# A hybrid mLSTM and forgetting-attention layer on eight cores: two blocks of 128 tokens half a sequence apart in place of 256 neighbouring tokens per core

### Which function is being tuned?

```python
SEQ, D_MODEL, M_HEADS, M_DH, F_HEADS, F_DH, Q_BLOCK = 2048, 1024, 4, 128, 8, 64, 128

h = rms_norm(x, norm_g) * (1 + scale) + shift          # (1, 2048, 1024)
u = h @ w_in                                           # mLSTM q,k,v,o,z,i,f; FoX q,k,v,z,f
qk = silu(causal_conv4(concat([m_q, m_k])))            # depthwise, over tokens
h_m = mlstm_chunkwise(mq, mk, mv, ig, lf)              # C_t = f_t C_{t-1} + exp(ig_t) v_t k_t^T
h_m = sigmoid(m_o) * h_m
y_m = head_layer_norm(h_m) * silu(m_z)

fq, fk = rms_norm(f_q), rms_norm(f_k)                  # per head
F = cumsum(logsigmoid(f_f))
logits[t, s] = fq_t . fk_s / sqrt(d) + F_t - F_s       # where s <= t, else -inf
h_f = softmax(logits) @ f_v
y_f = h_f * silu(f_z)
out = x + gate * (concat([y_m, y_f]) @ w_out)
```

### What was edited?

A core owns block `core` and block `core + 8` of the sixteen blocks of 128 tokens. The sequence is turned so that the first block stands at the end of the first half of the keys and the second at the end of the second half.

- Attention: the first block's queries make scores, exponentials and transposes for 1,024 keys and no longer for 2,048. A head has 6 score blocks (8 before) and 6 steps of four transposes (8 before): four steps hold two key tiles for both blocks, two steps hold four key tiles for the second block alone, with value products of 128 columns instead of 256. Every score block is 512 wide; the bias of the first block's last key block is a copy made on GpSimd.
- mLSTM: the state before the second block is the state before the first times a decay (`steps`), plus the sum of the seven tiles between, so there are two accumulation banks, two state sums, and 15 tiles of state where there were 14. The scores inside the blocks are two squares of 128 (before: 256 and 128 columns).
- The rows of the own tokens (`w_inter`, `g_max`) are loaded in two transfers each, with runs of 128 elements where there were runs of 256.
- Stage one: the gate chain has some more short operations, masks go by half rows, the own tiles read two ranges of tokens, and the convolution mends starts of blocks at 128 tokens in the first half only.

```diff
-    GROUPS = [min(4, PRE_T - 4 * g) for g in range((PRE_T + 3) // 4)]
+    GROUPS = [range(0, 4), range(4, 7), range(7, 11), range(11, 15)]
-    STEPS = TT // 2
+    TILES_AT = [[(r, t) for t in (2 * i, 2 * i + 1) for r in range(OT)] for i in range(SPAN_T // 2)]
+    TILES_AT += [[(1, SPAN_T + 4 * i + j) for j in range(4)] for i in range(2)]
+    STEPS = len(TILES_AT)
-    S_BLOCKS = [(r, c) for r in range(OT) for c in range(TB)]
+    BLOCKS = [HALF_SEQ * (r + 1) // NB for r in range(OT)]
+    S_BLOCKS = [(r, c) for r in range(OT) for c in range(BLOCKS[r])]
-    BESIDE = [(0, 1), (2,), (3,), (4,), (5,), (6,), (7,), ()]
-    EXPONENTIALS_AT = {3: (0, 0), 4: (0, 1), STEPS - 1: (1, 0)}
+    BESIDE = [(0, 1), (2,), (3,), (4,), (5,), ()]
+    EXPONENTIALS_AT = {2: 0, STEPS - 1: 1}
...
-        def own_rows(name):
-            return scratch[name].rearrange("(h c) t -> h c t", c=CORES)[0:M_HEADS, CORES - 1, :].unsqueeze(0).broadcast_to(
-                [P, M_HEADS, OWN])
+        def load_own_rows(name, row):
+            by_head = scratch[name].rearrange("(h c) t -> h c t", c=CORES)
+            for r in range(OT):
+                src = by_head[0:M_HEADS, CORES // OT * (r + 1) - 1, OWN - P:]
+                sp.dma_start(row[:, :, r * P:(r + 1) * P], src.unsqueeze(0).broadcast_to([P, M_HEADS, P])).then_inc(rows_landed, 16)
...
-                    ins = pe.matmul(ps[:, STATE_BANK + m % 2, 0:V_ROW], part[:, at % 2, j, :], vaug[m % 2][:, t, :],
-                                    start=(t == 0 and part is kw_hi), stop=(t == PRE_T - 1 and part is kw_lo))
+                    ins = pe.matmul(ps[:, STATE_BANK + r, 0:V_ROW], part[:, at % 2, j, :], vaug[m % 2][:, t, :],
+                                    start=(t == first and part is kw_hi), stop=(t == last and part is kw_lo))
...
-            for j in range(2):
-                kt = 2 * i + j
+            width = OWN if i < SPAN_T // 2 else P
+            for j in range(2 * OWN // width):
+                kt = TILES_AT[i][j * width // P][1]
                 for part in (pt_hi, pt_lo):
-                    ins = pe.matmul(ps[:, O_BANK + u % 2, 0:OWN], vf[n % 2][:, kt, h, :], part[:, (STEPS * u + i) % PT_RING, j * OWN:(j + 1) * OWN],
+                    ins = pe.matmul(ps[:, O_BANK + u % 2, OWN - width:OWN], vf[n % 2][:, kt, h, :],
+                                    part[:, (STEPS * u + i) % PT_RING, j * width:(j + 1) * width],
                                     start=(kt == 0 and part is pt_hi), stop=(kt == TT - 1 and part is pt_lo))
...
-            dve.wait_ge(c_half, m + 1)
-            dve.tensor_add(csum[:, :], ps[:, STATE_BANK + m % 2, HALF:V_ROW], chalf[:, :]).then_inc(c_sum, 1)
+            dve.wait_ge(c_half, OT * m + 1)
+            dve.tensor_add(csum[:, 0, :], ps[:, STATE_BANK, HALF:V_ROW], chalf[:, 0, :]).then_inc(c_sum, 1)
+            dve.wait_ge(c_half, OT * (m + 1))
+            dve.tensor_add(crest[:, :], ps[:, STATE_BANK + 1, HALF:V_ROW], chalf[:, 1, :]).then_inc(c_rest, 1)
+            dve.wait_ge(c_rest, m + 1)
+            dve.wait_ge(c_sum, OT * m + 1)
+            dve.scalar_tensor_tensor(out=csum[:, 1, :], in0=csum[:, 0, :], scalar=steps[:, m:m + 1], in1=crest[:, :], op0=ALU.mult, op1=ALU.add
+                                     ).then_inc(c_sum, 1)
...
+        def exponential(u, i):
+            act.wait_ge(max_ready, OT * u + (1 if i == 0 else OT))
+            r = min(i, 1)
+            row = logits[u % 2][:, i * HALF_SEQ:(i + 1) * HALF_SEQ]
+            act.activation(row, row, ACT.Exp, bias=neg_max[:, u % 2, r:r + 1], accum_out=row_sum[:, u, i:i + 1]).then_inc(exp_done, 1)
...
-                if u == F_HEADS - 1 and i >= 2:
+                if u == F_HEADS - 1 and i >= 1:
                     output(tail)
                     tail += 1
...
-        turned = np.roll(x[0], -OWN * (core + 1), axis=0)
+        turned = np.roll(x[0], -P * (core + SPAN_T + 1), axis=0)
```

More of the change, by code:

```diff
@@ L37 @@
 OWN = SEQ // CORES
-PRE = SEQ - OWN
 OT = OWN // P
-PRE_T = PRE // P
+HALF_SEQ = SEQ // OT
+SPAN_T = HALF_SEQ // P
+OWN_T = [SPAN_T * (r + 1) - 1 for r in range(OT)]
 M_HEADS, M_DH = 4, 128
@@ L195, in next_tile_pieces, with edges_before @@
     return [LOADS.index((("key" if t < M_HEADS else "own"), TILE_ORDER[t], piece)) for t in tiles if t < TILES for piece in range(2)]
+def edges_before(n):
+    return sum(u[0] == "key" and u[2] < TB // 2 or u[0] == "own" and u[1] < QF0 for u in UNITS[:n])
 def tails_before(n):
@@ L215, in stage_one @@
         "land", "stag", "wg", "cols", "const", "gcols", "own", "fcols"))
-    small, mod, eps, wg_land, resets, rows = (keep[n] for n in ("small", "mod", "eps", "wg_land", "resets", "rows"))
+    small, mod, eps, wg_land, resets, rows, steps = (keep[n] for n in ("small", "mod", "eps", "wg_land", "resets", "rows", "steps"))
     ps = keep["ps"]
@@ L497, in project @@
             else:
-                tok = slice(part * NB, (part + 1) * NB) if kind == "key" else slice(SEQ - OWN_IN, SEQ) if i < QF0 else slice(PRE, SEQ)
-                out = bank[:, 0:tok.stop - tok.start]
+                width = NB if kind == "key" else PART_IN if i < QF0 else P
+                out = bank[:, 0:NB] if kind == "key" else bank[:, 0:OT * width].rearrange("p (r t) -> p r t", t=width)
                 w_hi, w_lo = ks[slot_of(i)]
@@ L504, in project @@
                     for w, x in ((w_hi, h_hi), (w_hi, h_lo), (w_lo, h_hi)):
-                        ins = pe.matmul(out, w[:, k, :], x[:, k, tok], start=(k == 0 and w is w_hi and x is h_hi),
+                        if kind == "key":
+                            tokens = x[:, k, part * NB:(part + 1) * NB]
+                        else:
+                            tokens = x[:, k, :].rearrange("p (r t) -> p r t", t=HALF_SEQ)[:, :, HALF_SEQ - width:]
+                        ins = pe.matmul(out, w[:, k, :], tokens, start=(k == 0 and w is w_hi and x is h_hi),
                                         stop=(k == KT - 1 and w is w_lo))
@@ L523, in chain_end_row @@
             wait_chain(pe, "vector", "g_local")
-            signal(pe.matmul(ps[0:1, BANK_SMALL, 0:FOLDED], fold[0:FOLDED, 0, FOLD - 1:], ident[0:FOLDED, 0:FOLDED],
-                             start=True, stop=True), "tensor")
+            for z, end in enumerate((FOLD, P)):
+                ins = pe.matmul(ps[0:1, BANK_SMALL, z * FOLDED:(z + 1) * FOLDED], fold[0:FOLDED, 0, end - 1:end], ident[0:FOLDED, 0:FOLDED],
+                                start=True, stop=True)
+            signal(ins, "tensor")
         def chain_columns():
[L528 to L531, removed]
+            wait_chain(pe, "vector", "at_last")
+            for i, row in enumerate((R_BEFORE, R_AT0, R_AT1)):
+                pe.matmul(ps[0:FOLDED, BANK_SMALL, i:i + 1], rows[0:1, row, :], ones[0:1, 0:1], start=True, stop=True)
+            signal(pe.matmul(ps[:, BANK_SMALL, 4:4 + M_HEADS], ones[0:1, :], rows[0:1, R_OWN, OT * HEADS:OT * HEADS + M_HEADS], start=True, stop=True), "tensor")
         def chain_gcols():
@@ L847, in convolve @@
             u = ubuf[:, j % 2]
-            width, first = (NB, HALO) if kind == "key" else (OWN, CONV_K)
+            first = HALO if kind == "key" else CONV_K
             seen = taken_count(n)
             dve.wait_ge(taken_by["scalar"], seen)
-            start = cols[:, C_START + 2 * b + 1:C_START + 2 * b + 2] if kind == "key" else cols[:, C_START + CORES - 1:C_START + CORES]
-            edge = u[:, FOLD:FOLD + HALO] if kind == "key" else u[:, CONV_K - HALO:CONV_K]
             if kind == "key":
@@ L869, in convolve @@
                 dve.wait_ge(gates_stored, TB * 16)
-            acc_c = conv[:, 0:width]
-            dve.tensor_scalar(acc_c, u[:, first:first + width], tap(ch, HALO), cols[:, C_CONV_B + ch:C_CONV_B + ch + 1],
+            if kind == "key":
+                acc_c, taps = conv[:, 0:NB], [u[:, first - s:first - s + NB] for s in range(CONV_K)]
+            else:
+                parts = u[:, 0:OWN_IN].rearrange("p (r t) -> p r t", t=PART_IN)
+                acc_c = conv[:, 0:OWN].rearrange("p (r t) -> p r t", t=P)
+                taps = [parts[:, :, first - s:first - s + P] for s in range(CONV_K)]
+            dve.tensor_scalar(acc_c, taps[0], tap(ch, HALO), cols[:, C_CONV_B + ch:C_CONV_B + ch + 1],
                               ALU.mult, ALU.add).then_inc(conv_step, 1)
@@ L917, in column, with by_half, halves @@
             return fcols[0:FOLDED, i:i + 1]
+        def by_half(i):
+            return fcols[0:FOLDED, i:i + OT].unsqueeze(2).broadcast_to([FOLDED, OT, P])
+        def halves(f):
+            return f.rearrange("r (z t) -> r z t", t=P)
         def chain_sums():
@@ L966, in chain_exponents @@
+            dve.tensor_copy(steps[:, :], ps[:, BANK_SMALL, 4:4 + M_HEADS])
+            signal(dve.tensor_copy(c, ps[0:FOLDED, BANK_SMALL, 0:3]), "vector")
             wait_chain(dve, "vector", "columns")
             signal(dve.tensor_scalar(F[0], F[0], c[:, 0:1], None, ALU.max), "vector")
```

(47 more changed lines are left out.)

282 lines of the change are left out of this document (142 added, 140 removed).

### What did one profiled run look like?

How to read it: one execution, slowest core, us unless ns; L and a number is a source line. 1 busy time by engine, 2 the same in 40 slices (tenths; PEclk the granted TensorE clock), 3 DMA queues, 4 the chain that set the end, 5 groups by cost and what they waited for, 6 DMA issues and landing times.

```text
span 814.6 us, 9180 instructions; the slowest of 8 cores (804.0 to 814.6 us)
## 1 busy us (share of the span) xinstructions
PE 683.0 (84%) x3330; PEld 550.8 (68%) x3330; DVE 408.7 (50%) x754; ACT 297.6 (37%) x551; POOL 270.2 (33%) x238
## 2 busy tenths in 40 slices
PE   4847798999899999999999967961477589999896
PEld 1325576878687778788888856961466478788685
DVE  1094866624830106700017887631488677787623
ACT  1152654323231113311113325521354366776720
POOL 1266535014321115211101069605344341432520
PEclk9979999999999999999999998995687699999888
DMA  8942333134331113331112265653842215312501
GB/s 233 309 138 87 104 104 104 39 89 130 103 104 39 52 39 111 94 108 52 39 39 78 67 201 189 200 179 41 246 176 104 103 52 207 135 73 105 173 35 51
DMA packets 28430, 92.36 MB, mean 113 GB/s; under 512 B 3850, under 2 KB 5130, under 8 KB 24802
## 3 DMA queue, kind: packets, MB, share of 16 engines
q1 hardware_dynamic: 21458, 69.23, 27.4%
q0 software_dynamic: 6928, 22.55, 8.7%
HBM read 72.76 MB, written 19.01 MB: 113 GB/s over the span
## 4 chain that ended last, share of the span: by engine, by line
PE 56%; DVE 21%; DMA 10%; ACT 6%; issue 5%; POOL 1%; SPq 1%; ACTq 0%; DVEq 0%; POOLq 0%
PE ps L495 28%; PE ps L505 9%; PE ps L1469 4%; DMA late_land<-scratch_g_max 4%; PE ps L1449 3%; PE ps L1484 3%; DVE conv L875 3%; PE ps L1518 3%; DMA ada_land<-in_w_ada 3%; DVE ks_lo L295 2%; DVE h_lo L823 2%; PE ps L471 2%; DVE conv L871 2%; PE ps L550 2%; DVE xb L815 1%
## 5 line engine op out<-in xcount | busy, mean ns | idle before, releaser
L495 PE MATMUL ps<-g_hi,h_hi 128*128 128x512 f32 x384 | 154.8, 403 | 26.8 <-DVE h_lo L823 12.7
L495 PE MATMUL ps<-g_lo,h_hi 128*128 128x512 f32 x384 | 153.4, 399 | 0.0
L495 PE MATMUL ps<-g_hi,h_lo 128*128 128x512 f32 x384 | 153.3, 399 | 0.0
L495 PEld LDWEIGHTS ps<-g_hi,h_hi 128*128 128x128 f32 x384 | 72.9, 190 | 49.9 <-issue 15.7
L505 PE MATMUL ps<-h_hi,ks_hi 128*128 128x512 f32 (+2 forms) x288 | 98.4, 342 | 7.1 <-ACT ubuf L644 4.9
L505 PE MATMUL ps<-h_hi,ks_lo 128*128 128x512 f32 (+2 forms) x288 | 97.1, 337 | 0.0
L505 PE MATMUL ps<-h_lo,ks_hi 128*128 128x512 f32 (+2 forms) x288 | 97.0, 337 | 0.0
L495 PEld LDWEIGHTS ps<-g_lo,h_hi 128*128 128x128 f32 x384 | 73.0, 190 | 17.3 <-issue 0.2
L495 PEld LDWEIGHTS ps<-g_hi,h_lo 128*128 128x128 f32 x384 | 72.9, 190 | 17.4
L635 ACT ACTIVATE stag<-ps 128x512 f32<-128x512 f32 x32 | 18.9, 597 | 132.8 <-PE ps L495 129.1
L1698 DVE TENSOR_TENSOR pt_lo<-ps,pt_hi 128x512 fp32r<-128x512 f32 x64 | 44.2, 690 | 45.9 <-ACT pt_hi L1897 45.4
(11 more groups left out here) (234 smaller groups left out, 1327.8 us busy)
## 6 DMA issues: line engine op xcount, KB each, us to landing
land<-in_w_tiles SPq DMA_DIRECT2D x48, 256.0 KB, 4.2
ada_land<-in_w_ada SPq DMA_DIRECT2D x8, 1024.0 KB, 22.3
xb<-in_xT SPq DMA_DIRECT2D x16, 512.0 KB, 4.8
bias<-scratch_g SPq DMA_DIRECT2D x8, 1024.0 KB, 4.8
land<-in_w_groups SPq DMA_DIRECT2D x24, 256.0 KB, 3.3
scratch_k_f<-stag POOLq DMA_DIRECT2D x16, 256.0 KB, 2.8
scratch_k_m<-ubuf POOLq DMA_DIRECT2D x16, 256.0 KB, 2.9
scratch_v_f<-stag POOLq DMA_DIRECT2D x16, 256.0 KB, 2.7
```

What stands on the lines that cost most here:

```text
L495: ins = pe.matmul(bank, x[:, k, tok], w[:, k, :], start=(k == 0 and x is h_hi and w is g_hi), stop=(k == KT - 1 and x is h_lo))
```

### How long did it take before?

| | us |
|---|---|
| median of 3 runs | 819.15 (818.42 to 826.91) |
| profiled execution, slowest core | span 814.6 |
| all cores, profiled execution | 804.0 to 814.6 |
| stretch | PE busy of it | DVE | granted clock |
| 120 to 320 (projections) | 192.95 of 200 | 79.15 | 0.99 |
| 560 to 580 (mLSTM begins) | 1.64 of 20 | 3.03 | 0.50 |
| 600 to 620 (mLSTM) | 14.09 of 20 | 16.76 | 0.76 |
| 680 to 700 (attention) | 18.81 of 20 | 16.10 | 1.00 |

### What happened to the run time?

Slower: a run takes 0.8% more time than it did.

| | before | after |
|---|---|---|
| median | 820.7 us (15 runs) | 829.1 us (15 runs) |
| ratio to before | 1 | 1.008 (95%: 1.0044 to 1.0117) |
| profiled execution, cores | 804.0 to 814.6 us | 810.7 to 829.9 us |

The account below looks back on a forecast made before the run. Attention was taken as bound by TensorE and VectorE, both nearly full, stage two's start by the own-row load, stage one by TensorE. 819 - 22 (attention) + 5 (mLSTM) + 9 (row loads) = 811 us, range 798 to 827.

Parts of the forecast that it names:

- The row loads, 9 us: Start of stage two: own-row broadcast loads, 32 us on the chain, get half the run length and double the runs; 9 us added.
- a choice between none and 20: Row loads: 20 us added if each run had a fixed price only, none if bytes alone counted; 9 us taken.
- The remark that few engines carry them: Row loads: DMA engines 10 to 30% busy for over 20 us, so few engines carry many short runs.
- The mLSTM part, 5 us: mLSTM: a tile of state, two more short sums, longer last group per head; 5 us added in all with the longer fill.
- 1 us a head: mLSTM: estimated added time per head, partly on its serial chain.
- Attention, 22 us: Attention: two steps and two score blocks of eight go per head; about 19 us over seven heads plus 3 us saved.
- 5 to 6 were forecast: Attention, per pair of heads: 5 to 6 us saved; VectorE loses four splits and four block additions, 5.5 us.
- the 128-column value products save little: Attention, TensorE: transposes and scores go, but little of the value products; two late steps hold eight 128-column matmuls.
- The prediction's rows for it, 0.31 and 0.35 us: Profile rows cited for TensorE: a matmul of 128 columns lasts 0.31 us, one of 256 lasts 0.35.
- The 3 us for the first scores and the last head: Attention's ends: 3 us saved by the first head's scores and the last head's steps, beyond about 19 us.
- Stage one unchanged: Stage one: stays TensorE-bound, its time unchanged.
- The other side: Row loads pay per run, 20 us or more added; attention, held by its split chain, returns 12: about 832 us; slower 0.16.

### Why was the prediction wrong?

The prediction was 811 us (798 to 827) by the sum 819 - 22 + 5 + 9: attention saves 22 us, the mLSTM part and the row loads cost 5 and 9 us, stage one stays. Measured were 829.1 us in the median of all runs, and 0.8% above the kernel before. The main cause of the slower time: attention gave 12.8 us, and two stretches ahead of it, in which VectorE and DMA and not TensorE set the pace, took 9.9 and 9.4 us (medians of eight cores). The forecast missed by 9.2 us in attention, its largest error, by 4.9 us in the mLSTM part and by 5.0 us in stage one. With the rows in long runs, GpSimd's value subtraction cut short and the late weight loads left out, the same attention stood at 805.9 us, 1.5% below before (0.9 to 2.2%); these are cuts into work that the result needs, and show only what the three cost.

- **The row loads, 9 us: right in size.** The prediction said that the loads of the own rows are on the path and that halving their runs to 512 bytes costs 9 us. The stretch from stage one to the rows grew from 36.0 to 45.4 us, and with the rows back in 1 KB runs it was 35.4 us and the kernel took 817.9 us. Over eight profiles it was 41.0 to 46.0 us with the short runs and 35.3 to 36.0 with the long ones. That the size came out is partly luck: 9 us was a choice between none and 20, and about 3 us of it passed before the last of now four transfers was issued, which the prediction had not in its sum. Whether the rest is paid by runs or by transfers wasn't separated, since both were halved together. The remark that few engines carry them didn't last: engines were busy up to nine tenths after the change, at 12 to 30 GB/s.
- **The mLSTM part, 5 us: mis-sized, 9.9 us measured.** The step that failed was to price new operations by their work, 1 us a head. The time from the first gated output to the second went from 15.8 to 19.3 us. VectorE's sums, splits and products whose operands all lie in SBUF, and its normalization, stood still while a pass of GpSimd ran: the added state sum of 130 columns lasted 2.36 us beside one and 0.35 us alone. Operations that read PSUM kept their length, and so did the statistics with one SBUF input (0.29 us either way). With that pass cut short in both kernels the difference was 5.4 us, so 4.5 us, net, went with it. That the waiting is the cause rests on the lengths of the operations; what TensorE gained by having the values earlier wasn't tested by itself. With the added sum taken out the next such operation waited instead (1.86 us for 0.43), and 3.0 us came back over four heads. How the 5.4 us split between the extra tile, its longer groups and TensorE's lower clock there (0.76 before, 0.70 after, core 0) wasn't measured; one part is visible, the split of the scores at 1.29 us beside GpSimd's longer key split, 0.66 before. Nor are 4.5 and 5.4 us a clean division: the product of own queries and decay row grew from 0.42 to 1.03 us by meeting another pass of GpSimd, but with the value subtraction cut short it has such a meeting in the kernel before too (1.25 us). The trace of before had the sign: a split of 130 columns from SBUF that took 1.30 us on average, where a 512-column split out of PSUM takes 0.69.
- **Attention, 22 us: right way, mis-sized, 12.8 us measured.** The step that failed was to take the work that goes as time that goes. Six heads gave 12.8 us, 4.3 for a pair of heads where 5 to 6 were forecast. Heads without key transposes lost 2.7 us each (14.4 to 11.7), but in six of eight cores one of them took 12.8 to 13.3, and in each of these TensorE's granted clock was at 0.50 for 3.4 us around the start of that head, which before the change happened in no core. Heads with key transposes lost only 1.9 (18.1 to 16.2); there an exponential and the copies of the values, 3.1 us of ScalarE, now come in one piece, which no run tested as the reason. That the 128-column value products save little was right: 0.28 us each, as the 256-column ones beside them; a head has sixteen of them, eight in each late step. The prediction's rows for it, 0.31 and 0.35 us, are products of the mLSTM part, where the clock was lower. The 3 us for the first scores and the last head were 1.1 and nothing: from head 7 on both kernels take 39.8 us. The last head did lose its two steps, but after the change TensorE waited near the end of the seventh (core 1: busy 3.5 of 5 us, then 1.3 of 5), its granted clock fell from 1.00 to 0.50, and the last head began at 0.50 in all eight cores; before, in one, which took 42.2 us from there where the others took 39.6 to 40.3. With the new order of work and the later weight loads left out, two cores had their clock back by the first split of the last head: they took 38.2 us, all others with the new order 39.3 to 40.2. So by these stretches the clock took back about 1.6 to 2.5 us (an estimate) of what the last head saved. And the seventh head grew by 1.1 us although it has two steps less, as the ring of output weights, with two landing buffers, sets its pace; without the later transfers it was 15.7 us, so 3.3 us went there.
- **Stage one unchanged: not resolved.** The median core ended it 5.0 us later. Two of the cores stood behind a granted clock of about 0.8 that lasted to about 180 us, but without them the median is 543.1 and not 543.4 us. In the profiles of two kernels with the old stage one it ended at 538.4 and 540.2 us, in six with the new one at 538.9 to 543.4 us. A cost of 2 to 3 us can be there; no run isolates it.
- **The other side.** The way to a slower time that the prediction named, 832 us by loads that pay per run and attention that returns only 12 us, had the second half right; its first half assumed 20 us for the loads, and it didn't name the mLSTM part. The range, to 827 us, ended 2 us below the measured median.

The Trainium skill, page "SBUF — State Buffer", section "SBUF: two separate sides", says that VectorE and GpSimd share a pair of ports under an exclusive lock, taken for a whole instruction by a VectorE operation with two SBUF inputs or in a two-port mode, and that the loser waits in full. This trace agrees: 2.35 us for a sum that began 0.13 us after a GpSimd pass of 2.34 us, while operations that read PSUM ran at their usual length beside such passes (0.55 us for 384 columns).

### What carries over to other kernels?

A change that trims the busy stage also touches the short serial stages ahead of it. Price an operation there not by its columns but by what runs beside it: look at which operations of VectorE that read SBUF alone start inside a pass of GpSimd, and at what will start there after the change, since an edit moves such meetings as well as removing them. A small broadcast load on the path is not priced by its bytes: count its runs and its transfers, and look at when the last one is issued. When a stage gets shorter, what was loaded beside it needs a look: a ring of two buffers that was fast enough for the old pace may set the new one, and a gap in which TensorE waits can cost it its clock in the stage behind.

### What did the runs show of the hardware?

- A VectorE operation with SBUF operands alone, 130 columns, took 2.36 us beside a GpSimd pass and 0.35 us without; removing it moved the wait to the next one (1.86 us for 0.43). Statistics with one SBUF input kept their 0.29 us.
- The broadcast loads of the rows started about 40 runs a microsecond in their quiet parts, whether a run had 512 bytes or 1 KB; twice the runs in twice the transfers for the same 1 MB took 5 to 11 us more over eight profiles, about 3 us of it before the last one was issued.
- Near the end of the seventh head after the change TensorE was busy 1.3 of 5 us (core 1), and its granted clock then stood at 0.50 for 10.2 us in all, the last of them with TensorE busy 3.0 of 3 us.
- Two cores of one die (2 and 3) showed a granted clock of 0.81, with short stretches at 0.50, from 22 to about 180 us of an execution, and ended stage one 3 and 10 us behind the median.
